# Fetching the tokens of experts 1 to 7 by an indirect DMA instead of by one-hot products

### What is the reference?

```python
def swiglu(v, wg, wu, wd):
    return (jax.nn.silu(v @ wg) * (v @ wu)) @ wd

def moe_swiglu(v, router, wg, wu, wd):
    logits = (v @ router).astype(F32)
    top_val, top_idx = lax.top_k(logits, TOP_K_EXPERTS)          # 2 of 8
    top_w = jax.nn.softmax(top_val, axis=-1)
    combine = jnp.sum(jax.nn.one_hot(top_idx, N_EXPERTS, dtype=F32) * top_w[..., None], axis=-2)
    y = jnp.zeros_like(v)
    for e in range(N_EXPERTS):
        y = y + combine[..., e:e + 1] * swiglu(v, wg[e], wu[e], wd[e])
    return y
# v: (1, 256, 1024) float32; wg, wu: (8, 1024, 2816); wd: (8, 2816, 1024)
```

### What was edited?

For experts 1 to 7 the one-hot products are no longer made. ScalarE writes the normed tokens as plain float32 (`u_nat` scaled in place), GpSimd stores them in a scratch in HBM, and during the expert before, TensorE multiplies `psel` by a column of token numbers, which gives the token of each slot; VectorE turns that into integers, GpSimd fetches the 128 rows with an indirect DMA, and TensorE transposes them in the places where the products stood. Expert 0 keeps its one-hot products.

```diff
+        token_of = sb("token_of_slot", NE, u32)
+        token_ids = sb("token_ids", NT)
+        v_dram = nc.dram_tensor("v_rows", (SEQ, D), f32).ap()
...
+        XN = T + 4096
...
+            pool.iota(token_ids[:, :], [[P, NT]], base=0, channel_multiplier=1,
+                      allow_small_or_imprecise_dtypes=True).then_inc(token_ids_ready, 1)
...
+            def gather_rows():
+
+                for t in range(NT):
+                    pool.wait_ge(v_nat, t + 1)
+                    pool.dma_start(v_dram[t * P:(t + 1) * P, :], u_nat(t)).then_inc(v_stored, 16)
+                pool.wait_ge(v_stored, 16 * NT)
+                for e in range(1, NE):
+                    pool.wait_ge(slots_ready, e)
+                    pool.wait_ge(gathered, 2 * e)
+                    pool.indirect_dma_start(out=wk(XN, D), out_offset=None, in_=v_dram[:, :],
+                                            in_offset=bass.IndirectOffsetOnAxis(ap=token_of[:, e:e + 1], axis=0))\
+                        .then_inc(tokens_landed, 16)
...
+                if layer == 1:
+                    gather_rows()
                 norm(3 * layer + 2)
...
+                            if e == 0 and k == 2:
+                                act.wait_ge(v_lo, NT)
+                                for t in range(NT):
+                                    nc.scalar.activation(u_nat(t), u_nat(t), ACT.Copy, scale=rstd(4, t)).then_inc(v_nat, 1)
...
-                                dve.wait_ge(gathered, 2 * e + 2)
+                                if e == 0:
+                                    dve.wait_ge(gathered, 2)
                                 dve.wait_ge(ct_done, e + 1)
                                 place_tokens(e + 1, onehot)
+                            if kind == "down" and j == 3 and e + 1 < NE:
+                                dve.wait_ge(slots_done, e + 1)
+                                V.tensor_copy(token_of[:, e + 1:e + 2], bank(5, 1, SEQ)).then_inc(slots_ready, 1)
...
+                    def tokens_of_slots():
+
+                        for t in range(NT):
+                            last = TE.matmul(bank(5, 1, SEQ), psel[:, t * P:(t + 1) * P].bitcast(f32), token_ids[:, t:t + 1],
+                                             start=t == 0, stop=t == NT - 1)
+                        last.then_inc(slots_done, 1)
+
+                    def turn_rows(half):
+
+                        for c in range(4):
+                            last = TE.transpose(bank(6 + half, P, c * P), wk(XN + (4 * half + c) * P, P), ident[:, :])
+                        last.then_inc(gathered, 1)
...
+                            if j == 2 and e + 1 < NE:
+                                pe.wait_ge(onehot, 4 * e + 8)
+                                pe.wait_ge(ct_out, e + 1)
+                                tokens_of_slots()
                             if j == 6:
                                 if e + 1 < NE:
-                                    pe.wait_ge(onehot, 4 * e + 8)
-                                    pe.wait_ge(ct_out, e + 1)
+                                    pe.wait_ge(slots_ready, e + 1)
                                     comb_transposed()
...
                             if j in (8, 9) and e + 1 < NE:
                                 if j == 8:
                                     pe.wait_ge(comb_added, 2 * e)
-                                gather(j - 8, onehot, 4 * e + 8, gathered)
+                                pe.wait_ge(tokens_landed, 16 * (e + 1))
+                                turn_rows(j - 8)
```

More of the change, by code:

```diff
@@ L176, in build @@
         v_hi, v_lo, vt_act, vt_dve = sem("v_hi"), sem("v_lo"), sem("vT_act"), sem("vT_dve")
+        v_nat, v_stored, slots_done, slots_ready = (sem("v_natural"), sem("v_stored"), sem("slots_done"),
+                                                    sem("slots_ready"))
+        tokens_landed, token_ids_ready = sem("tokens_landed"), sem("token_ids_ready")
         router_done, gap, gap_exp = sem("router_done"), sem("gap"), sem("gap_exp")
@@ L1759, in gather @@
                         last.then_inc(done, 1)
+                    def tokens_of_slots():
[7 more added lines that the diff above has]
+                        last.then_inc(gathered, 1)
+                    pe.wait_ge(token_ids_ready, 1)
                     def comb_transposed(done=ct_done, begun=None):
@@ L1847, in _ @@
                             comb_transposed(o_ct, o_used)
+                            pe.wait_ge(v_nat, NT)
                             for half in range(2):
-                                gather(half, o_onehot, e * 4 + 4, o_gathered)
+                                for c in range(4):
+                                    for t in range(NT):
+                                        last = TE.matmul(bank(6 + half, P, c * P), u_nat(t)[:, (4 * half + c) * P:(4 * half + c + 1) * P],
+                                                         psel[:, t * P:(t + 1) * P].bitcast(f32), start=t == 0, stop=t == 1)
+                                last.then_inc(o_gathered, 1)
                             with pe.Fori(0, NS) as j:
```

### What does the profiler show before the change?

How to read it: one execution, slowest core, us unless ns; L and a number is a source line. 1 busy time by engine, 2 the same in 40 slices (tenths; PEclk the granted TensorE clock), 3 DMA queues, 4 the chain that set the end, 5 groups by cost and what they waited for, 6 DMA issues and landing times.

```text
span 1638.9 us, 20095 instructions
## 1 busy us (share of the span) xinstructions
PE 1615.3 (99%) x7727; PEld 1327.3 (81%) x7727; DVE 1284.1 (78%) x1520; ACT 1007.3 (61%) x1307; POOL 38.8 (2%) x70
## 2 busy tenths in 40 slices
PE   9999999999999999999999999999999999999996
PEld 8887888888888787888788888787888878888775
DVE  5786887555556786887698998989898898898984
ACT  5655434544455656434577777777777777777774
POOL 3100000000000100000000000000000000000000
PEclk9999999999999999999799999999999999999999
DMA  8434435665555344445699999999999999999980
GB/s 284 152 129 154 155 129 188 194 195 181 190 187 179 132 145 149 144 145 190 226 365 351 363 352 335 350 333 362 352 335 351 328 364 345 339 354 330 353 291 26
DMA packets 291188, 410.78 MB, mean 251 GB/s; under 512 B 15842, under 2 KB 221460, under 8 KB 291092
## 3 DMA queue, kind: packets, MB, share of 16 engines
q1 hardware_dynamic: 289440, 407.69, 73.5%
q10 hardware_dynamic: 1652, 1.80, 0.3%
HBM read 408.38 MB, written 1.05 MB: 250 GB/s over the span
## 4 chain that ended last, share of the span: by engine, by line
PE 95%; DVE 3%; issue 1%; ACT 0%; DMA 0%; POOL 0%; ACTq 0%; POOLq 0%; DVEq 0%
PE ps L1378 28%; PE ps L1380 28%; PE ps L1379 27%; PE ps L1600 2%; PE ps L1771 1%; PE ps L1777 1%; PE ps L1473 1%; PE ps L1758 1%; PE ps L1435 1%; PE ps L1757 1%; DVE wlo L863 1%; PE ps L1483 1%; DVE arena L1128 0%; PE ps L1578 0%; DVE arena L1123 0%
## 5 line engine op out<-in xcount | busy, mean ns | idle before, releaser
L863 DVE TENSOR_TENSOR wlo<-arena,whi 128x1024 fp32r<-128x1024 f32 x774 | 911.7, 1221 | 152.9 <-ACT whi L517 137.6
L517 ACT ACTIVATE whi<-arena 128x1024 fp32r<-128x1024 f32 x774 | 773.5, 1052 | 156.7 <-PE ps L1380 148.8
L1378 PE MATMUL ps<-whi,ahi 128*128 128x512 f32 (+1 forms) x2040 | 818.9, 401 | 1.0 <-issue 1.0
L1380 PE MATMUL ps<-wlo,ahi 128*128 128x512 f32 (+1 forms) x2040 | 796.6, 390 | 0.0
L1379 PE MATMUL ps<-whi,alo 128*128 128x512 f32 (+1 forms) x2040 | 795.1, 390 | 0.0
L1378 PEld LDWEIGHTS ps<-whi,ahi 128*128 128x128 f32 x2040 | 383.9, 188 | 82.6 <-issue 6.9
L1380 PEld LDWEIGHTS ps<-wlo,ahi 128*128 128x128 f32 x2040 | 383.3, 188 | 81.4
L1379 PEld LDWEIGHTS ps<-whi,alo 128*128 128x128 f32 x2040 | 384.4, 188 | 77.6 <-issue 4.1
L863 DVE TENSOR_TENSOR alo<-ps,ahi 128x256 fp32r<-128x256 f32 (+3 forms) x135 | 69.9, 521 | 54.8 <-ACT ahi L517 40.2
L647 ACT ACTIVATE ahi<-ps 128x256 fp32r<-128x256 f32 x88 | 33.8, 384 | 101.7 <-PE ps L1777 101.7
L517 ACT ACTIVATE ahi<-ps 128x512 fp32r<-128x512 f32 (+2 forms) x47 | 28.2, 609 | 68.5 <-PE ps L1698 29.5
(11 more groups left out here) (206 smaller groups left out, 840.8 us busy)
## 6 DMA issues: line engine op xcount, KB each, us to landing
arena<-in_moe_wg SPq DMA_DIRECT2D x176, 512.0 KB, 5.2
arena<-in_moe_wu SPq DMA_DIRECT2D x176, 512.0 KB, 6.8
arena<-in_moe_wd SPq DMA_DIRECT2D x176, 512.0 KB, 6.1
arena<-in_w_in SPq DMA_DIRECT2D x112, 512.0 KB, 4.5
arena<-in_w_branch SPq DMA_DIRECT2D x24, 512.0 KB, 4.2
arena<-in_dense_wg SPq DMA_DIRECT2D x22, 512.0 KB, 4.0
arena<-in_dense_wu SPq DMA_DIRECT2D x22, 512.0 KB, 5.0
arena<-in_dense_wd SPq DMA_DIRECT2D x22, 512.0 KB, 4.2
```

Source lines behind the costliest of these rows:

```text
L517: return nc.scalar.activation(dst, src, ACT.Copy)
L863: return V.tensor_tensor(dst, src, hi.bitcast(f32), ALU.subtract)
L1378: TE.matmul(o, ahi[:, sa], whi[:, sw], start=start, stop=False)
L1380: return TE.matmul(o, ahi[:, sa], wlo[:, sw], start=False, stop=stop)
```

### How long did it take before?

| what | value |
|---|---|
| time, median of 3 runs | 1638.92 us (1637.47 to 1639.09) |
| the profiled execution | 1640.61 us, span 1638.9 us |
| TensorE busy | 1615.3 us (99%) |
| VectorE busy | 1284.1 us (78%) |
| ScalarE busy | 1007.3 us (61%) |
| GpSimd busy | 38.8 us (2%) |
| moved by DMA | 410.78 MB, mean 251 GB/s |
| share of TensorE in the chain that ended last | 95% |

### Did it help?

The kernel now needs 0.6% less time.

The changed kernel takes 1629.51 us (median of 4 runs, 1627.01 to 1631.54) where the kernel before takes 1639.01 us (4 runs, 1637.47 to 1641.05): a ratio of 0.994, 95% interval 0.9928 to 0.9952, so 9.5 us less, between 7.9 and 11.8 us by the interval. The profiled execution of the changed kernel was its fastest, 1627.01 us.

A forecast was written before the change was run, and what follows sets the result against it. TensorE was taken to bound the expert layer: 3.48 us removed less 0.9 and 0.2 us added gives 2.4 us an expert, 16.5 us for seven, so 1622.5 us, range 1617 to 1632.

The forecast's parts named there:

- TensorE sets the end where the change acts: In the expert layer TensorE is busy for 99.96 of each 100 us and bounds the kernel.
- Products go out at 1.74 us a half, transposes come in at 0.11 us each: Experts 1 to 7: two halves of one-hot products removed, 3.48 us an expert; eight transposes added, 0.9 us.
- What leaves TensorE's stream comes off the end nearly whole: Expert layer: time taken from TensorE shortens the kernel almost fully, net 2.4 us an expert, 16.5 us for seven.
- The slots' product, which gives the token of each slot, costs 0.2 us: Two one-column products for the slots' tokens, put at 0.11 us each, add 0.2 us an expert.
- The fetch and the weights have room: Fetched rows are needed some 40 us after the fetch starts; transfers need about 361 GB/s in place of 346.
- The strongest way to the slower side: GpSimd's row fetch makes TensorE wait at the ninth slice, 5 us a time: about 1657 us; chance of slower 0.07.

### Why was the prediction right in direction and too high in size?

The main cause of the 9.5 us by which the kernel is faster is that TensorE, which sets the time of the expert layer, has less to do: a set of 16 one-hot products took 2.02 us from its start to the second weight product behind it, four transposes take 0.67 us. The forecast was 16.5 us less. About 7 us of it were lost in two places: a wait of TensorE that the removed products had covered (5.5 us) and the product that gives the token of each slot (1.6 us more than was put down for it).

- **TensorE sets the end where the change acts: right.** In the kernel before it was busy for 99.96 of every 100 us. With one-hot products put back for the second half alone an expert took 99.36 us, between 100.29 before and 98.73 with the change.
- **Products go out at 1.74 us a half, transposes come in at 0.11 us each: right.** The first half shows it whole: 2.02 us to 0.67 us, 1.35 us less, where the forecast had 1.74 - 0.44 = 1.30 us.
- **What leaves TensorE's stream comes off the end nearly whole: this step failed.** The forecast added up instruction times and didn't ask what the removed products covered. The products of the second half stood between the transposes of an expert's eleventh and last slice and the weight products that take them. Meanwhile ScalarE writes the high half of these transposes and VectorE the low half, and VectorE had two low halves of weights, 2.36 us, ahead of it in its stream. The low half had ended 0.70 us before the weight product behind the one-hot products began; with the short set TensorE is done first, stands, and goes on 0.1 us after the low half has ended. With that low half moved ahead of the weights in VectorE's order, and nothing else touched, the gap vanished, the second set fell from 1.46 to 0.67 us and the kernel from 1629.5 to 1623.7 us; about 1 us of that is the same wait in the eighth expert, which the kernel before had already. The wait that the change laid open thus cost 0.79 us an expert, 5.5 us in seven. The trace of the kernel before had a sign of it: in the eighth expert, where no products for a next one stand at this place, TensorE stood idle for 0.97 us. That VectorE takes its work strictly in order is also what the Trainium skill says (PSUM — Partial Sum Buffer, "Engine vs sequencer instructions"); the trace agrees: the low half starts at 984.66, right behind the weights that began at 982.38, though its input had been there since about 983.6 (ScalarE's high half began at 983.19 and took 0.37 us).
- **The slots' product, which gives the token of each slot, costs 0.2 us: mis-sized.** It costs 0.45 us: the passage at the combining products, behind which it stands, takes 1.94 us with the product left out and 2.39 us with it. The forecast counted two products at the distance of transposes; the trace has four records an expert, 0.16 to 0.25 us each. That is 0.23 us more an expert, 1.6 us in seven.
- **The fetch and the weights have room: right.** The rate of all transfers rose from 346 to 358 GB/s in a stretch of 100 us (the forecast had about 361; its own terms, 346 raised by 2.4% and 0.5 MB more in 98 us, make about 360). From 830 to 1600 us the weights' queue still waited 467.0 us for buffers, against 507.9 before. With six of seven fetches left out an expert took 98.93 us, no less than 98.73. The strongest way to the slower side, TensorE waiting for the rows, didn't come about: a fetch lands 7.9 to 9.2 us after its issue, and the rows are turned 38 to 40 us after it (issue at 838.18 and turning at 875.89 for expert 1, 934.59 and 974.62 for expert 2).

The sum for an expert: the forecast took out 3.48 us of products and put in 0.88 us of transposes and 0.22 us for the slots' product, which leaves 2.38 us (16.7 us in seven, written as 16.5); the two sets save 0.10 us more than it had, the wait takes 0.79 us and the slots' product 0.23 us more. That leaves 1.46 us, or 10.2 us in seven, beside 9.5 us by the medians (7.9 to 11.8). It rests on distances inside an expert; the time of whole experts differs by up to 0.2 us from one trace to another for a reason left open here.

### What carries over to other kernels?

An instruction on the engine that sets the time may also be cover for a chain on other engines. Before counting its removal as gain, look at what stands right behind it, what that waits for, and how long before that instruction's start this was ready. Here it was ready 0.70 us before, and the set became 1.35 us shorter: the 0.65 us beyond, and the 0.1 us from the end of the low half to the next product, come near the 0.79 us that were lost. A place where the same chain runs without the cover, as in the eighth expert here, shows the wait before the change is made. If the operand is late because it stands behind less urgent work in an engine's order, moving it forward gives the lost part back.

### What did the runs show that I had not expected?

A product of one column isn't nearly free: two of them, in float32 with 128 x 128 weights, took 0.45 us of TensorE, as much as four transposes of 128 columns. The set of four took 0.67 us up to the second weight product; without the usual 0.23 us from the first weight product to the second, 0.44 us are left.

The idle time beside an instruction understates a stall where the record before it runs on: 0.55 us were shown, 0.79 us came back.

The fetch of 128 rows of 4 KB took 8.4 us from issue to landing (median of 7) beside the weights' stream. The Trainium skill fits 2.0 us plus bytes / 436e3 for one DMA from GpSimd's queue (DMA: Bandwidth & Descriptors, "Anatomy of one DMA — SWDGE (gpsimd) path"), which is 3.2 us for 0.5 MB as an estimate. Measured here, with the 16 engines' share at 1.05 between 1000 and 1100 us, it was over twice that, and the measured time is the one to go by. The changed kernel's list of DMA issues (count, median us to landing):

```profile
arena<-v_rows,token_of_slot POOLq DMA_INDIRECT x7, 8.4
```
